# Decoder block with linear attention, a state space scan and experts: splitting the projection weights in place, with the output units a row pair later

### Which function is being tuned?

```python
def reference(x, norm_mix_w, w_in, ...):
    h = rmsnorm(x, norm_mix_w[l])
    proj = h @ w_in[l]                       # 2048 x 1024 by 1024 x 3096
    q, k, v, g, a_low, z, xbc, dt_raw = jnp.split(proj, split_pts, axis=-1)
    log_a = jax.nn.log_sigmoid((a_low @ gla_w_alpha_up[l] + gla_b_alpha[l]).astype(f32)) / GLA_GATE_NORM
    o = gla_chunked(qh, kh, vh, log_a.reshape(bsz, seqlen, GLA_HEADS, GLA_DK))
    ...
    y = ssd_chunked(xs, dt, a_neg, bm, cm)   # xs, bm, cm: xbc after a causal convolution and silu
    ...
    mixed = jnp.concatenate([gla_out, ssd_out], axis=-1).astype(x.dtype)
    x = x + mixed @ w_out[l]
    h2 = rmsnorm(x, norm_ffn_w[l])
    x = x + moe_ffn(h2, router_w[l], router_b[l], moe_w_gate[l], ...)   # top 4 of 32 experts
    return rmsnorm(x, final_norm_w)
```

### What does the change do?

The raw unit now lands in the slot of `u2` where its low part will stand (`uraw` lies over `u2`), so the low part is written over the raw one, and four raw units can be under way. Units 12 to 15 are loaded, split and stored in pair 1 and not in pair 0. `x_in`, `residual`, `sum_out` and `h2_out` are issued on ScalarE's queue inside `body`; the second tile of x is loaded at the start into `xres`. GpSimd writes its first tables after the norms of tiles 0 and 1. ScalarE no longer waits for all parameters before its first norm. On VectorE the second tile's `route` comes after `taps(2)`, `qkv` and `gla_decay`, on TensorE the second `logits` after the first half of unit 8. Lines left out below are further moved `unit_hi` and `unit_lo`, the new order of the last transfers, and more of the same waits.

```diff
@@ -185,9 +185,9 @@
+            with ExitStack() as unsplit:
+                uraw = unsplit.enter_context(nc.sbuf_tensor("uraw", [P, 4, 2, 2048], F32))
             u2 = pa("u2", [4, 2, 2048], F32R)
-            with ExitStack() as splitting:
-                rawu = splitting.enter_context(nc.sbuf_tensor("rawu", [P, 2, 2048], F32))
             mhi = pa("mhi", [2, D], F32R)
@@ -432,6 +432,7 @@
             sp.dma_start(xin[:, :], x[0, 0:P, :]).then_inc(d_x, 16)
+            sp.dma_start(xres[:, 1, :], x[0, P:2 * P, :]).then_inc(d_x1, 16)
             small = [
@@ -446,15 +447,16 @@
-            def raw_unit(n):
-
-                if n >= 2:
-                    sp.wait_ge(v_ul, n - 1)
+            def raw_unit(s, n, at):
+
+                if n >= 4:
+                    released(sp, s, n - 4, at)
+                    stored(sp, n - 4)
                 m, k, c = kind(n)
-                dst = rawu[:, n % 2, :].rearrange("p (k n) -> p k n", k=KD if m == "x" else 4)
+                dst = uraw[:, n % 4, 1, :].rearrange("p (k n) -> p k n", k=KD if m == "x" else 4)
                 w = ov if m == "out" else wv
                 cols_ = slice(c, c + (256 if m == "x" else HALF))
-                sp.dma_start(dst, w[:, k:k + (KD if m == "x" else 4), cols_]).then_inc(d_ru[n % 2], 16)
+                sp.dma_start(dst, w[:, k:k + (KD if m == "x" else 4), cols_]).then_inc((d_un if at else d_ru)[n % 4], 16)
@@ -465,10 +467,13 @@
                 elif at == 1:
-                    stored(sp, n + 12)
+                    released(sp, 0, n + 8, 0)
+                    stored(sp, n + 8)
                 else:
                     released(sp, s - 1, n + 12, at - 1)
-                if at == 1:
+                    if at == 2:
+                        stored(sp, n + 12)
+                if at == 1 or at == 2 and n >= 12:
                     stored(sp, n)
@@ -504,55 +500,32 @@
-            raw_unit(0)
-            raw_unit(1)
-            x_in(1)
-            x_in(2)
+            for n in range(4):
+                raw_unit(0, n, 0)
             def body(s, at):
-                rec, post, tx, more = parts(at)
-                q, p = s - 2, s - 1
                 if at == 0:
-                    for n in range(2):
+                    for n in range(4):
                         store_unit(n)
-                        raw_unit(n + 2)
-                    x_in(3)
-                    for n in range(2, 8):
-                        store_unit(n)
-                        raw_unit(n + 2)
-                    x_in(4)
-                    for n in range(8, 16):
-                        store_unit(n)
-                        if n + 2 < 16:
-                            raw_unit(n + 2)
-                    for n in range(3):
+                    raw_unit(0, 4, 0)
+                    for n in range(5, 12):
+                        raw_unit(0, n, 0)
+                        store_unit(n - 1)
+                elif at == 1:
+                    for n in range(3, 12):
                         unit(1, n, 1)
-                    return
-                unit(s, 3, at)
-                if post:
-                    after(sp, "dve_x2.a1", q)
-                    sum_out(q, 0)
-                    after(sp, "dve_x2.b1", q)
-                    sum_out(q, 1)
-                unit(s, 4, at)
-                if tx:
-                    x_in(s * 2 + 3)
-                if post:
-                    h2_out(q, 0)
-                    h2_out(q, 1)
-                unit(s, 5, at)
-                residual(p, 0, not post)
-                for n in range(6, 10):
-                    unit(s, n, at)
-                residual(p, 1, not post)
-                unit(s, 10, at)
-                if more:
-                    x_in(s * 2 + 4)
-                for n in range(11, 16):
-                    unit(s, n, at)
+                    raw_unit(1, 12, 1)
+                    for n in range(13, 16):
+                        raw_unit(1, n, 1)
+                        store_unit(n - 1)
+                else:
+                    for n in range(3, 16):
+                        unit(s, n, at)
                 if at + 1 < PAIRS:
...
                         unit(s + 1, n, at + 1)
+                        if at < 2 and n == 0:
+                            store_unit((11, 15)[at])
                 else:
@@ -641,25 +614,26 @@
-            tini = ramp[:, :, :].rearrange("p a b -> p (a b)").bitcast(I32).rearrange("p (s two) -> p s two", two=2)
...
-            pool.wait_ge(d_tabinit, 32)
-
             def own_wait(n):
...
                                    ALU.add).then_inc(gate_ran, 1)
+
+            def first_tables():
+
+                tini = ramp[:, :, :].rearrange("p a b -> p (a b)").bitcast(I32).rearrange("p (s two) -> p s two", two=2)
...
+                pool.dma_start(tab_v[:, 1024:1536], tini[:, 0:256, :].rearrange("p s two -> p (s two)")).then_inc(d_tabinit, 16)
+                pool.dma_start(xacc_d[SEQ:SEQ + P, :], xres[:, 0, :]).then_inc(d_spare, 16)
+                pool.dma_start(h2_d[SEQ:SEQ + P, :], xres[:, 0, :]).then_inc(d_spare, 16)
@@ -698,8 +672,10 @@
-            for j in range(3):
-                norm_root(j, j)
+            norm_root(0, 0)
+            norm_root(1, 1)
+            first_tables()
+            norm_root(2, 2)
@@ -841,26 +819,58 @@
         def _(act):
-            parameters_ready(act)
+            act.preload_act_table(ACT.Exp)
...
+            def x_in(j):
+                after(act, "pe_tx.tx", j - 2 if isinstance(j, int) and j == 2 else j - 1)
+                act.dma_start(xin[:, :], x[0, bass.ds(j * P, P), :]).then_inc(d_x, 16)
+
+            def residual(p, t, fresh):
+
+                if fresh:
+                    if t == 0:
+                        act.wait_ge(d_spare, 32)
+                    else:
+                        after(act, "pe_tx.tx", 1)
+                else:
+                    after(act, "pe_th.th2", (p - 1) * 2 + t)
+                    act.wait_ge(d_h2[t], p * 16)
+                act.dma_start(xres[:, t, :], x[0, bass.ds((p * 2 + t) * P, P), :]).then_inc(d_xres[t], 16)
+
+            def sum_out(p, t):
+                act.dma_start(xacc_d[bass.ds((p * 2 + t) * P, P), :], xres[:, t, :]).then_inc(d_x2[t], 16)
+
+            def h2_out(p, t):
+                after(act, "act_h2.h2", p * 2 + t)
+                act.dma_start(h2_d[bass.ds((p * 2 + t) * P, P), :], xres[:, t, :]).then_inc(d_h2[t], 16)
+
             def norm_sq(j):
-                act.wait_ge(d_x, j * 16 + 16)
-                done(act.activation(junk[:, :], xin[:, :], ACT.Square, scale=1.0 / 32.0, accum_out=st[:, 0:1]), "act_norm.sq")
+
+                second = isinstance(j, int) and j == 1
+                if second:
+                    act.wait_ge(d_x1, 16)
+                elif isinstance(j, int) and j == 0:
+                    act.wait_ge(d_x, 16)
+                else:
+                    act.wait_ge(d_x, j * 16)
+                src = xres[:, 1, :] if second else xin[:, :]
+                done(act.activation(junk[:, :], src, ACT.Square, scale=1.0 / 32.0, accum_out=st[:, 0:1]), "act_norm.sq")
...
                 after(act, "p_norm.rstd", j)
-                done(act.activation(xin[:, :], xin[:, :], ACT.Copy, scale=st[:, 1:2]), "act_norm.xn")
+                rows = xres[:, 1, :] if isinstance(j, int) and j == 1 else xin[:, :]
+                done(act.activation(rows, rows, ACT.Copy, scale=st[:, 1:2]), "act_norm.xn")
...
-                act.wait_ge(d_ru[n % 2], n // 2 * 16 + 16)
-                if n >= 4:
-                    released(act, 0, n - 4, 0)
-                    stored(act, n - 4)
-                act.activation(u2[:, n % 4, 0, :], rawu[:, n % 2, :], ACT.Copy).then_inc(a_uh, 1)
+                if n < 12:
+                    act.wait_ge(d_ru[n % 4], n // 4 * 16 + 16)
+                else:
+                    landed(act, 1, n)
+                act.activation(u2[:, n % 4, 0, :], uraw[:, n % 4, 1, :], ACT.Copy).then_inc(a_uh, 1)
@@ -957,12 +965,12 @@
                     after(act, "dve_x2.a1", q)
+                    sum_out(q, 0)
                     sum_sq(q * 2, 0)
...
                     after(act, "dve_x2.b1", q)
+                    sum_out(q, 1)
                     sum_sq(q * 2 + 1, 1)
-                    h2_of(q, 0)
-                    h2_of(q, 1)
                 if split:
@@ -970,27 +978,33 @@
                     unit_hi(4)
+                if post:
+                    for t in range(2):
+                        h2_of(q, t)
+                        h2_out(q, t)
+                x_out(s, 1)
+                if tx:
+                    x_in(a + 3)
+                if split:
+                    unit_hi(5)
+                if rec:
+                    decays(b)
+                x_out(s, 2)
+                if split:
+                    unit_hi(6)
+                if rec:
+                    qk_out(b)
                 if tx:
...
                     norm_sq(a + 3)
-                x_out(s, 1)
```

(151 more changed lines are left out.)

### What did one profiled run look like?

The page is one execution under the profiler, slowest core; times in us unless marked ns, Lnnn a source line. Parts: engine busy times, 40 slices in busy tenths (PEclk is TensorE's granted clock), DMA queues, the critical chain, the costliest instruction groups (busy, mean ns, idle before and its releaser), DMA issues.

```text
span 3679.3 us, 59016 instructions
## 1 busy us (share of the span) xinstructions
PE 3445.7 (94%) x22297; PEld 3182.8 (87%) x22297; DVE 2146.4 (58%) x2762; ACT 1660.8 (45%) x2161; POOL 612.2 (17%) x835
## 2 busy tenths in 40 slices
PE   4799999999998599999999999999999999999993
PEld 3588778788886599999999999988888899999993
DVE  3543443443554555555665666666776777777774
ACT  3433232233232244444444544455555565656664
POOL 1000111111112311111111111121211221211211
PEclk8899999999998699999999999999999999999996
DMA  8887777777784555555566566566665776777776
GB/s 321 317 313 304 259 254 285 257 263 290 274 301 152 173 175 168 172 180 177 166 193 198 183 206 191 185 209 197 214 212 186 225 223 207 231 220 226 238 231 245
DMA packets 474927, 829.93 MB, mean 226 GB/s; under 512 B 19104, under 2 KB 420656, under 8 KB 457920
## 3 DMA queue, kind: packets, MB, share of 16 engines
q1 hardware_dynamic: 450384, 752.18, 59.1%
q0 software_dynamic: 24432, 76.27, 8.9%
HBM read 729.23 MB, written 99.16 MB: 225 GB/s over the span
## 4 chain that ended last, share of the span: by engine, by line
PE 64%; DMA 1%; DVE 1%; ACT 0%; issue 0%; POOL 0%; DVEq 0%; POOLq 0%; SPq 0%; ACTq 0%
PE acc L2212 21%; PE acc L2214 10%; PE acc L2208 10%; PE acc L2209 10%; PE acc L2210 10%; PE tpm L2191 2%; PE tpm L2185 2%; DMA fin<-xacc_d 0%; DMA xacc_d<-ybuf,tabm 0%; DMA xg<-h_d,tab 0%; DVE fin L1780 0%; DMA tab<-tab_d 0%; DVE wlo L1695 0%; ACT squares L1214 0%; ACT ybuf L1165 0%
## 5 line engine op out<-in xcount | busy, mean ns | idle before, releaser
L1695 DVE TENSOR_TENSOR wlo<-raw,whi 128x2048 fp32r<-128x2048 f32 x388 | 887.7, 2288 | 304.0 <-ACT whi L1150 304.0
L2212 PE MATMUL acc<-xhl,whi 128*128 128x512 f32 (+3 forms) x2304 | 766.8, 386 | 2.4 <-ACT ybuf L1165 2.4
L1150 ACT ACTIVATE whi<-raw 128x2048 fp32r<-128x2048 f32 x388 | 741.3, 1911 | 19.8 <-DMA raw<-in_moe_w_gate 19.1
L661 POOL TENSOR_TENSOR gate_op<-gate_op 1x1 f32<-1x1 f32 x346 | 161.0, 465 | 2919.2 <-ACT ybuf L1165 877.1
L2214 PE MATMUL acc<-xhl,wlo 128*128 128x256 f32 (+3 forms) x2304 | 624.2, 271 | 0.0
L2208 PE MATMUL acc<-xhl,whi 128*128 128x272 f32 (+3 forms) x1792 | 535.7, 299 | 9.1 <-DVEq L1750 9.1
L2209 PE MATMUL acc<-xhl,whi 128*128 128x272 f32 (+3 forms) x1792 | 530.8, 296 | 0.0
L2210 PE MATMUL acc<-xhl,wlo 128*128 128x272 f32 (+3 forms) x1792 | 530.7, 296 | 0.0
L2212 PEld LDWEIGHTS acc<-xhl,whi 128*128 128x128 f32 x2304 | 431.8, 187 | 68.2 <-issue 2.6
L2214 PEld LDWEIGHTS acc<-xhl,wlo 128*128 128x128 f32 x2304 | 437.4, 190 | 0.0
L2212 PE MATMUL acc<-ahl,whi 128*128 128x512 f32 (+3 forms) x1152 | 386.8, 387 | 0.0
(11 more groups left out here) (289 smaller groups left out, 5827.9 us busy)
## 6 DMA issues: line engine op xcount, KB each, us to landing
u<-split_d SPq DMA_DIRECT2D x116, 2048.0 KB, 8.5
raw<-in_moe_w_gate SPq DMA_DIRECT2D x130, 1024.0 KB, 5.2
raw<-in_moe_w_up SPq DMA_DIRECT2D x130, 1024.0 KB, 5.1
raw<-in_moe_w_down SPq DMA_DIRECT2D x128, 1024.0 KB, 6.8
split_d<-u SPq DMA_DIRECT2D x16, 2048.0 KB, 9.2
rawu<-in_w_in SPq DMA_DIRECT2D x12, 1024.0 KB, 11.6
xin<-in_x SPq DMA_DIRECT2D x16, 512.0 KB, 9.7
xres<-in_x SPq DMA_DIRECT2D x16, 512.0 KB, 6.5
```

What stands on the lines that cost most here:

```text
L661: pool.tensor_tensor(gate_op[0:1, 0:1], gate_op[0:1, 1:2], gate_op[0:1, 1:2], ALU.add).then_inc(gate_ran, 1)
L1150: act.activation(whi[:, q % RING, :, :], raw[:, q % RING, :, :], ACT.Copy).then_inc(a_hi, 1)
L1695: dve.tensor_tensor(wlo[:, q % RING, :, :], raw[:, q % RING, :, :], whi[:, q % RING, :, :].bitcast(F32), ALU.subtract).then_inc(v_lo, 1)
L2212: pe.matmul(into[:, 0:2 * n].rearrange("p (c n) -> p c n", c=2), hi_, of[:, k, :, 0:n], start=(k == 0), stop=False)
```

### How fast was the old version?

| what | value |
|---|---|
| time, median of 3 runs (lowest, highest) | 3680.06 us (3678.12, 3684.24) |
| time of the profiled execution | 3680.9 us |
| its span | 3679.3 us |
| TensorE matmul busy | 3445.7 us, 94% |
| VectorE, ScalarE, GpSimd busy | 58%, 45%, 17% |
| TensorE busy in tenths, first five of 40 slices | 4 7 9 9 9 |
| granted TensorE clock in tenths, first five of 40 slices | 8 8 9 9 9 |

### What was expected?

The prediction took TensorE to set the first stage's pace, nearly full in steady pairs. Its terms, 57 - 8 + 18 - 2 = 65 us won, gave 3615 us, range 3588 to 3645.

### Faster or slower?

The kernel now needs 2.7% less time.

The changed kernel took 3581.52 us (median of four, 3579.48 to 3587.30) against 3679.09 us for the kernel before (3674.51 to 3684.24): a ratio of 0.9734, 95% interval 0.9714 to 0.9753, or 97.6 us less. The profiled execution has a span of 3585.3 us against 3679.3 us.

The account below looks back on a forecast made before the run.

Parts of the forecast that it names:

- the term for these pairs: Steady pairs: of 33 us of TensorE waits for second logits and scaled q and k, 18 us counted as won.
- ScalarE's new work: Steady pairs: eight transfer issues a pair go to ScalarE, which has room; counted as 2 us lost.
- The opening: Before pair 0: x's second tile at once, GpSimd's table writes later; first piece at 25 instead of 39.7, 15 us won.
- Pair 0: First row pair: twelve units instead of sixteen and four buffers; pair 1 starts near 125, 42 us won besides the opening.
- 12 MB at 380 GB/s: Pair 0: bytes taken out by moving four units, at an estimated rate for busy stretches, are 32 us.
- Pair 1: Second row pair: splits and stores four units, so gives back about 8 us.
- The way to the slower side: First stage: transfer waits in ScalarE's queue stall every pair's evictions by 15 us, 105 us over seven, giving 3720; slower 0.05.
- the start as a whole: Opening, pair 0 and pair 1 together: 57 us won less 8 us given back, 49 us.

### Why was the prediction wrong?

It forecast 3615 us (3588 to 3645), and the kernel took 3581.5: the direction was right, the gain was 98 us instead of 65, and the range was left at its fast end.

**The main cause of the gain is the order of instructions in the steady row pairs, 57 of the 98 us.** It moves TensorE's second logits behind half a projection unit, VectorE's route behind the scaling of q and k, and ScalarE's norms of new x tiles behind the exponentials of the decays. With these moves alone made in the kernel before, it took 3620.1 us against 3677.2, and the pairs 2 to 6 took 638.1 us together, as in the changed kernel, against 692.8 before. The order around the logits alone, on all three engines, gave 24 to 25 us (3653.2), the earlier x tile's norm moved alone 28 us (3649.2).

The step that failed is the term for these pairs. The prediction saw the two waits, for the scaled q and k and for the second logits, 33 us in all in six pairs, counted 18 of them as won, and took off 2 for ScalarE's new work; measured are 54.7 us. Two things were missed:

- Both waits end completely, and the prediction had the cause of the wait for q and k in the wrong place. It expected it to shrink because VectorE scales q and k earlier. With that order and the logits' place changed in the kernel before, this wait stayed at 16.4 us of 16.6 (pairs 2 to 6). It came from ScalarE, which stood 6.3 us in one pair waiting for the transfer of an x tile, in front of the exponentials that q and k need; with that tile's norm alone moved behind them, the wait was gone. In front of the logits ScalarE stood 2.3 us for another x tile, but that isn't the whole cause of that wait: moving the logits alone on TensorE ended it (3665.3 us, with a new wait of 8.9 us for VectorE), and putting them alone back into the changed kernel, where ScalarE takes the exponentials first, brought 5.5 us of it back.
- The clock behind the waits wasn't priced. The same matmuls of these pairs were busy for 660.9 us before and 638.1 after, 22.8 us, because the granted clock fell from 2.4 to 1.2 GHz for a while after such waits. One stretch of the kernel before, behind a wait of 4.0 us, shows it: a mean granted clock of 0.68 for 10 us, and 1.00 after that.

```profile
474.00:484.00 10.00, 9.57 (x54) 9.19 (x55) 2.54 (x9) 2.12 (x5) 0.00 (x0) 0.68 0.61 257
484.00:491.00 7.00, 7.00 (x51) 6.32 (x51) 3.90 (x14) 2.29 (x5) 0.00 (x0) 1.00 0.78 293
```

The Trainium skill describes such a case in "TensorE: Matmul & The Clock Gate", section "HAM oscillation — how this bites in real kernels": a loop in which the wait for a transfer puts TensorE back to the lower clock in every round. The trace agrees: in each of the pairs 2 to 6 the mean granted clock was under 1.00 (0.94 to 0.99), though TensorE's waits here were for ScalarE and VectorE.

**The opening was right in size.** The prediction counted 15 us for loading the second x tile at once and writing GpSimd's tables later; the first x piece starts at 25.4 us instead of 39.7, 14.3 us. The rows of both traces show how: GpSimd's first root for a norm ran at 14.66 us, behind its table writes, and runs at 5.97; the second tile's squares ran at 21.91 us and run at 7.62. A third part wasn't counted: ScalarE no longer waits for all parameters, and its first squares start at 4.33 us instead of 9.10. This stretch was read from the two traces and not run by itself, so how the 14.3 us divide among the three isn't shown.

```profile
9.10 1.04 ACT L851 ACTIVATE junk<-xin 128x1024 bf16<-128x1024 f32 x1
...
14.66 0.57 POOL L675 TENSOR_TENSOR st<-st,mhalf 128x1 f32<-128x1 f32 x1
...
21.91 1.06 ACT L851 ACTIVATE junk<-xin 128x1024 bf16<-128x1024 f32 x1 [0.93 <-DMA xin<-in_x]
```
```profile
4.33 1.06 ACT L860 ACTIVATE junk<-xin 128x1024 bf16<-128x1024 f32 x1 [2.10 <-DMA xin<-in_x]
...
5.97 0.56 POOL L649 TENSOR_TENSOR st<-st,mhalf 128x1 f32<-128x1 f32 x1
...
7.62 1.04 ACT L860 ACTIVATE junk<-xres 128x1024 bf16<-128x1024 f32 x1
```

**Pair 0 was too hopeful.** The prediction counted 42 us (pair 1 at 125 instead of 181.9, less the opening); pair 0 became 25.5 us shorter, and pair 1 starts at 142.1. The saving was spread over all of pair 0, but the transfers of units 12 to 15 stand at its end. Counted from the first x piece, the split of raw unit 11 starts after 91.1 us before and 88.1 after: up to there the same raw units and nearly the same stores are moved, and they come only 3.0 us earlier with four slots. ScalarE still waited 16.7 us for raw unit 4, whose load is issued at 36.2 us, behind the first four stores. What is won lies behind unit 11: 51.0 us to the start of pair 1 before, 28.7 after.

```profile
130.84 1.92 ACT L863 ACTIVATE u<-rawu 128x2048 fp32r<-128x2048 f32 x1 [4.49 <-DMA rawu<-in_w_in]
```
```profile
50.11 1.91 ACT L873 ACTIVATE u<-uraw 128x2048 fp32r<-128x2048 f32 x1 [16.69 <-DMA uraw<-in_w_in]
```

With the output units put back into pair 0 it took 133.1 us instead of 116.7, so their move is worth 16.4 us there and not the 32 us that 12 MB at 380 GB/s would be. The rate was near (372 GB/s), the bytes were not: pair 0 moved 43.4 MB, and 48.3 MB with the output units put back, 5 MB fewer and not 12, because reads for pair 1 move up, the first of them from 144.8 to 111.5 us. With the output units put back, the first matmul of pair 1 waited 12.2 us for its unit; in the changed kernel it waits 0.8 us, for VectorE. How the other 9.1 us divide between the slots and the rest wasn't tried.

**Pair 1 was forecast 8 us longer and became 5.0 shorter.** The four splits show no cost there: with the output units put back into pair 0, and so without splits in pair 1, it took 123.9 us against 123.2. The later norm saves in pair 1 about what it saves in other pairs: moved alone in the kernel before, it made pair 1 123.6 us long instead of 128.2. So the start as a whole came out near its forecast by luck: 44.8 us against 49, because pair 0 was too hopeful and pair 1 too gloomy.

**The way to the slower side didn't happen.** ScalarE's queue, with the row transfers in it, was feared to hold back the evictions. The pairs 2 to 6 take 638.1 us with the transfers on either queue. The Trainium skill says in "DMA: Bandwidth & Descriptors", section "Issuing engines are not separate DMA queues", that transfers run on the same DMA engines whichever engine issues them, and that a second issuer saves only the time of issuing. The two runs agree, with no difference in these pairs.

The experts' 6.0 us more (2470.8 against 2464.8) aren't shown to be an effect of the change: the stretch from the schedule to the end took from 2461.9 to 2470.2 us in the four variants of the kernel before that change only the order in the first stage.

### What carries over to other kernels?

A short wait of TensorE that recurs in every round is worth more than its length: where the granted clock falls after it, the same matmuls take longer, here 22.8 us on top of 31.9. Follow such a wait back through all the engines; here both waits led to an in-order engine that waited for a transfer needed later, ahead of work that TensorE needed now. Moving that transfer's work back ended one of them; the other went when TensorE's own order changed. And bytes taken out of a stretch aren't all won, since others can move up into their place: 12 MB were taken out of pair 0, which then moved 5 MB less and was 16 us shorter.

### What did the runs show of the hardware that wasn't expected?

Waits of at most 1.6 us, once a pair, cost more in clock than in waiting: with the second logits put back into the changed kernel, 5.5 us of waits came with 10.9 us more of matmul time (649.0 against 638.1 busy) in the pairs 2 to 6, at a mean granted clock of 0.98. With no wait at all the clock stood at 1.00 for these 638 us. The price of a microsecond of waiting isn't constant: in the kernel before with the order around the second logits moved, 16.4 us of waits for q and k came with 7.9 us more of matmul time (646.0); with the norm alone moved, 11.8 us of waits for the logits came with 14.8 (652.9). Why they differ isn't shown.

The same 16 matmuls of the second logits show both levels: 3.62 us in the kernel before, behind a wait of 3.16 us, and 1.86 us in the changed kernel, with none ahead.

```profile
526.39 3.62 PE L1941 MATMUL pm<-rw,mT 128*128 128x32 f32 x16 [3.16 <-ACT eb L890]
```
```profile
467.64 1.86 PE L1965 MATMUL pm<-rw,mT 128*128 128x32 f32 x16
```
